# New keys and the last rows of the convolution: turned in 32 by 32 blocks by VectorE instead of by TensorE

### What does this kernel compute?

```python
hh, bg, cg, q, k, v, gc, ga = split_proj(h_p @ w_in[l])
yc, conv_p = conv_branch(hh, bg, cg, jnp.zeros(...), conv_w[l])
...
nk_p.append(k.reshape(k.shape[:3] + (2 * D_QK,)))   # (528, 8 heads, 128): the new keys, an output
nv_p.append(v)                                      # the new values, an output
nc_p.append(conv_p)                                 # last two rows of the short convolution's input
...                                                 # the same three for the 8 streams of 16 rows
```

### Which lines change?

`kT` is no longer turned by TensorE. Ahead of its part of unit v, VectorE turns it in blocks of 32 by 32 into `k_blocks`: partition 32a + r holds, for each block b of 32 tokens, the 32 features 32a to 32a + 31 of token 32b + r. A store of whole rows is then not possible from one partition, so ScalarE issues 12 stores for a head (4 groups of features, each prompt, streams and meta) in runs of 32 numbers (128 bytes) instead of 3 in runs of 128 numbers (512 bytes). They are issued after ScalarE's part of unit v, where its copies of the keys were. The last rows of the convolution are turned in one VectorE operation out of `u_last`, now 32 wide and cleared at the start, and stored by 8 issues instead of 2. The values are turned as before. Counts of semaphores follow; the rest of the diff only has those.

```diff
@@ -123,12 +123,12 @@
         h_buf, u_buf, conv = (lo_place(*x) for x in (("h_buf", [P, T], F32, at), ("u_buf", [P, T], F32, at + T), ("conv", [P, TOK], F32, at + 2 * T)))
         gate, kT = sb("gate", [P, 2, TOK]), sb("kT", [P, T])
         u_hist = sb("u_hist", [P, STREAMS, NEW + 2])
-        u_last = sb("u_last", [P, KT, 18])
+        u_last = sb("u_last", [P, KT, 32])
         hist_T = sb("hist_T", [P, KT, 19])
         taps = hist_T[:, :, 16:19]
         vT, qT = sb("vT", [P, T]), sb("qT", [P, TOK])
         q_maps = sb("q_maps", [P, STREAMS, 32])
-        k_rows, v_rows = sb("k_rows", [P, 6, P]), sb("v_rows", [P, 6, P])
+        k_blocks, v_rows = sb("k_blocks", [P, 21, 32]), sb("v_rows", [P, 6, P])
         prob = sb("prob", [P, 2, META + SEQ])
         mix = sb("mix", [P, 2, META + SEQ])
@@ -144,7 +144,7 @@
         x_rows.append(kcT[:, 0:D])
         meta_rows = kcT[0:META, D:2 * D]
         state_rows = mixT[0:20, 0:2, :].rearrange("p a b -> p (a b)")
-        last_rows = mixT[0:18, 0:2, :].rearrange("p a b -> p (a b)")
+        u_blocks = conv[:, TOK - 32 * KT:TOK].rearrange("p (k c) -> p k c", k=KT)
         gated = kT[:, 0:TOK]
         square, root, ones, eps, gain = sb("square", [P, TOK]), sb("root", [P, TOK]), sb("ones", [P, P]), sb("eps", [P, 1]), sb("gain", [P, 2])
...
@@ -175,9 +175,9 @@
-        fill_t = lambda i, n: 10 * i - 8 + n
+        fill_t = lambda i, n: 9 * i - 8 + n
         fill_o = lambda i, n: 7 * i - 7 + n
-        rows_t = lambda i, n: n if isinstance(i, int) and i == 0 else fill_t(i, T_ROWS + n)
+        rows_t = lambda i: 0 if isinstance(i, int) and i == 0 else fill_t(i, T_ROWS)
         fill_s = lambda i, n: 5 * (i - 1) + n
         T_SAMPLE, T_PROMPT, T_ROWS = 3, 4, 8
         O_TURN, O_ROWS, O_SAMPLE, O_PROMPT, O_NORM = 2, 3, 4, 5, 6
...
@@ -472,18 +473,17 @@
                     last = pe.matmul(bank_o[:, P * t:SEQ], v_rows[:, t, :], mixT[:, t, P * t:SEQ], start=False, stop=(t == QB - 1))
                 last.then_inc(s["o_full"], 1)
-            def turn_rows(i, n):
-                src, u = ((kT, 5), (vT, 6))[n]
+            def turn_rows(i):
                 for half in range(2):
-                    pe.wait_ge(evicted[half], NU * i + u + 1)
-                wait(pe, s["t_free"], rows_t(i, n))
+                    pe.wait_ge(evicted[half], NU * i + 7)
+                wait(pe, s["t_free"], rows_t(i))
                 for t in range(QB):
-                    last = pe.transpose(bank_t[:, P * t:P * (t + 1)], src[:, META + P * t:META + P * (t + 1)], ident)
+                    last = pe.transpose(bank_t[:, P * t:P * (t + 1)], vT[:, META + P * t:META + P * (t + 1)], ident)
                 last.then_inc(s["t_full"], 1)
-                wait(pe, s["r_free"], 2 * i + n)
-                pe.transpose(bank_r[:, 0:P], src[:, META + SEQ:T], ident)
-                pe.transpose(bank_r[0:32, P:2 * P], src[:, 0:32], ident).then_inc(s["r_full"], 1)
+                wait(pe, s["r_free"], i)
+                pe.transpose(bank_r[:, 0:P], vT[:, META + SEQ:T], ident)
+                pe.transpose(bank_r[0:32, P:2 * P], vT[:, 0:32], ident).then_inc(s["r_full"], 1)
             def sum_squares(i):
@@ -492,18 +492,7 @@
                 pe.matmul(bank_n, ones[:], square[:, SEQ:TOK], start=True, stop=True)
                 pe.matmul(bank_o[:], ones[:], square[:, 0:SEQ], start=True, stop=True).then_inc(s["o_full"], 1)
-            def turn_last():
-                pe.wait_ge(s["hist_ready"], KT)
-                for half in range(2):
-                    pe.wait_ge(evicted[half], NU * HEADS)
-                    for k in range(4):
-                        last = pe.transpose(bank_u[half][0:18, P * k:P * (k + 1)], u_last[:, 4 * half + k, :], ident)
-                last.then_inc(s["last_turned"], 1)
             def body(i, units, attend):
-                if not units:
-                    turn_last()
                 for u in range(NU):
                     if units:
                         unit(i, u, attend)
...
@@ -537,8 +525,8 @@
                             sum_squares(i)
                     if not units and u >= 6:
                         branch_product(0, u, u % 2, (lambda: prompt_values(i)) if u == 6 else None)
-                    if units and u >= 6:
-                        turn_rows(i, u - 6)
+                    if units and u == 7:
+                        turn_rows(i)
             turns(pe, body, lambda q, par, end: branch_product(1, 2 * q + par, par))
@@ -642,24 +630,32 @@
                 act.copy(ya[:, bass.ds(i - 1, 1), first:first + w].rearrange("p a t -> p (a t)"), bank_o[:, 0:w])
                 act.activation(square[:, first:first + w], bank_o[:, 0:w], ACT.Square).then_inc(s["o_free"], 1)
-            def take_rows(i, n):
-                if n == 0:
-                    wait(act, s["kv_stored"], 96 * i)
-                rows = (k_rows, v_rows)[n]
-                act.wait_ge(s["t_full"], rows_t(i, n) + 1)
-                act.copy(rows[:, 0:QB, :], bank_t[:].rearrange("p (t c) -> p t c", c=P)).then_inc(s["t_free"], 1)
-                act.wait_ge(s["r_full"], 2 * i + n + 1)
-                act.copy(rows[:, 4, :], bank_r[:, 0:P])
-                act.copy(rows[0:META, 5, :], bank_r[0:META, P:2 * P]).then_inc(s["r_free"], 1)
-                act.wait_ge(s["t_free"], rows_t(i, n) + 1)
-                act.wait_ge(s["r_free"], 2 * i + n + 1)
-                which = "kv"[n]
-                out = d["new_" + which + "_prompt"][0, 0, :, bass.ds(i, 1), :].rearrange("t a c -> t (a c)")
-                act.dma_start(out[0:META, :], rows[0:META, 5, :]).then_inc(s["kv_stored"], 16)
-                act.dma_start(out[META:META + SEQ, :].rearrange("(b p) c -> p b c", p=P), rows[:, 0:QB, :]).then_inc(s["kv_stored"], 16)
-                out = d["new_" + which + "_sample"][0, :, :, bass.ds(i, 1), :].rearrange("s q a c -> (s q) (a c)")
-                act.dma_start(out, rows[:, 4, :]).then_inc(s["kv_stored"], 16)
+            def take_rows(i):
+                wait(act, s["v_stored"], 48 * i)
+                act.wait_ge(s["t_full"], rows_t(i) + 1)
+                act.copy(v_rows[:, 0:QB, :], bank_t[:].rearrange("p (t c) -> p t c", c=P)).then_inc(s["t_free"], 1)
+                act.wait_ge(s["r_full"], i + 1)
+                act.copy(v_rows[:, 4, :], bank_r[:, 0:P])
+                act.copy(v_rows[0:META, 5, :], bank_r[0:META, P:2 * P]).then_inc(s["r_free"], 1)
+                act.wait_ge(s["t_free"], rows_t(i) + 1)
+                act.wait_ge(s["r_free"], i + 1)
+                out = d["new_v_prompt"][0, 0, :, bass.ds(i, 1), :].rearrange("t a c -> t (a c)")
+                act.dma_start(out[0:META, :], v_rows[0:META, 5, :]).then_inc(s["v_stored"], 16)
+                act.dma_start(out[META:META + SEQ, :].rearrange("(b p) c -> p b c", p=P), v_rows[:, 0:QB, :]).then_inc(s["v_stored"], 16)
+                out = d["new_v_sample"][0, :, :, bass.ds(i, 1), :].rearrange("s q a c -> (s q) (a c)")
+                act.dma_start(out, v_rows[:, 4, :]).then_inc(s["v_stored"], 16)
+            def store_k(i):
+                act.wait_ge(s["k_turned"], i + 1)
+                prompt = d["new_k_prompt"][0, 0, :, bass.ds(i, 1), :].rearrange("t a c -> t (a c)")
+                sample = d["new_k_sample"][0, :, :, bass.ds(i, 1), :].rearrange("s q a c -> (s q) (a c)")
+                for a in range(4):
+                    rows, cols = slice(32 * a, 32 * (a + 1)), slice(32 * a, 32 * (a + 1))
+                    act.dma_start(prompt[META:META + SEQ, cols].rearrange("(b r) c -> r b c", r=32), k_blocks[rows, 0:16, :]).then_inc(s["k_stored"], 16)
+                    act.dma_start(sample[:, cols].rearrange("(b r) c -> r b c", r=32), k_blocks[rows, 16:20, :]).then_inc(s["k_stored"], 16)
+                    act.dma_start(prompt[0:META, cols], k_blocks[32 * a:32 * a + META, 20, :]).then_inc(s["k_stored"], 16)
             def take_roots(i):
                 act.wait_ge(s["o_full"], fill_o(i, O_NORM) + 1)
@@ -669,18 +665,12 @@
                 act.activation(root[:, SEQ:TOK], bank_n, ACT.Sqrt, bias=eps[:, 0:1], scale=1.0 / P)
                 act.activation(root[:, 0:SEQ], bank_o[:], ACT.Sqrt, bias=eps[:, 0:1], scale=1.0 / P).then_inc(s["o_free"], 1)
-            def store_last():
+            def send_last():
                 act.wait_ge(s["last_turned"], 1)
-                act.wait_ge(s["o_full"], fill_o(HEADS - 1, O_PROMPT) + 1)
-                for half in range(2):
-                    last = act.copy(last_rows[:, 512 * half:512 * (half + 1)], bank_u[half][0:18, :])
-                last.then_inc(s["rows_copied"], 1)
-            def send_last():
-                act.wait_ge(s["rows_copied"], 1)
-                act.dma_start(d["new_conv_prompt"][0, 0], last_rows[0:2, :]).then_inc(s["last_stored"], 16)
-                act.dma_start(d["new_conv_sample"][0].rearrange("s j c -> (s j) c"), last_rows[2:18, :]).then_inc(s["last_stored"], 16)
```

(46 more changed lines are left out.)

### What does the profiler show before the change?

One profiled execution on the slowest core, in us unless ns is written; L12 is line 12 of the kernel. 1 busy time (PEld: TensorE's weight loads), 2 busy tenths in 40 slices (PEclk: granted clock), 3 DMA queues, 4 the chain that ended last, 5 costly groups with the idle time before them and its releaser, 6 DMA issues.

```text
span 1172.1 us, 20109 instructions
## 1 busy us (share of the span) xinstructions
PE 1148.9 (98%) x7145; PEld 1019.0 (87%) x7145; DVE 738.1 (63%) x1353; ACT 596.9 (51%) x1007; POOL 88.2 (8%) x91
## 2 busy tenths in 40 slices
PE   9999999999999999999999999999999999999996
PEld 8999999999999998999989999887888888878862
DVE  3326345365463653645555765667899999899945
ACT  3233343434434334343456743303788888888952
POOL 0000000000000000000000000011222222222113
PEclk9999999999999999999999999999999999999999
DMA  6623425315252152431623345823799999999926
GB/s 204 171 78 100 119 67 153 95 48 159 77 151 77 54 152 77 128 107 47 176 79 89 88 117 161 287 90 130 284 359 356 354 362 369 382 367 377 369 73 256
DMA packets 178484, 210.64 MB, mean 180 GB/s; under 512 B 14054, under 2 KB 141543, under 8 KB 178428
## 3 DMA queue, kind: packets, MB, share of 16 engines
q1 hardware_dynamic: 155440, 188.07, 48.4%
q10 hardware_dynamic: 13644, 10.77, 2.9%
q0 software_dynamic: 9344, 11.03, 2.7%
HBM read 200.19 MB, written 32.71 MB: 199 GB/s over the span
## 4 chain that ended last, share of the span: by engine, by line
PE 81%; DMA 6%; DVE 5%; ACT 3%; issue 2%; DVEq 1%; SPq 0%; ACTq 0%; POOLq 0%
PE bank_u L348 13%; PE bank_u L349 13%; PE bank_u L350 13%; DMA first_up<-in_w_gate_up 5%; PE banks L1578 3%; PE banks L1576 3%; PE banks L1577 3%; PE bank_u L364 3%; PE bank_u L365 3%; PE bank_u L366 3%; PE bank_s L452 2%; DVE w_lo_space L1712 2%; PE banks L1566 2%; PE banks L1601 2%; PE banks L1600 2%
## 5 line engine op out<-in xcount | busy, mean ns | idle before, releaser
L348 PE MATMUL bank_u<-x_hi,w_hi 128*128 128x320 f32 (+2 forms) x1024 | 326.0, 318 | 0.4 <-DVE x_lo L791 0.4
L349 PE MATMUL bank_u<-x_lo,w_hi 128*128 128x320 f32 (+2 forms) x1024 | 318.3, 311 | 0.0
L350 PE MATMUL bank_u<-x_hi,w_lo 128*128 128x320 f32 (+2 forms) x1024 | 317.1, 310 | 0.0
L348 PEld LDWEIGHTS bank_u<-x_hi,w_hi 128*128 128x128 f32 x1024 | 192.5, 188 | 8.5 <-issue 7.0
L349 PEld LDWEIGHTS bank_u<-x_lo,w_hi 128*128 128x128 f32 x1024 | 192.9, 188 | 0.0
L350 PEld LDWEIGHTS bank_u<-x_hi,w_lo 128*128 128x128 f32 x1024 | 192.8, 188 | 0.0
L786 DVE TENSOR_TENSOR w_lo<-w_raw,w_hi 128x1024 fp32r<-128x1024 f32 x80 | 97.8, 1222 | 114.5 <-ACT w_hi L552 113.8
L552 ACT CAST w_hi<-w_raw 128x1024 fp32r<-128x1024 f32 x80 | 83.5, 1043 | 41.9 <-issue 28.4
L1576 PE MATMUL banks<-w_hi_space,xT_hi 128*128 128x512 f32 x256 | 102.5, 400 | 0.0
L1578 PE MATMUL banks<-w_hi_space,xT_lo 128*128 128x512 f32 x256 | 99.9, 390 | 0.0
L1577 PE MATMUL banks<-w_lo_space,xT_hi 128*128 128x512 f32 x256 | 99.8, 390 | 0.0
(11 more groups left out here) (310 smaller groups left out, 2183.3 us busy)
## 6 DMA issues: line engine op xcount, KB each, us to landing
w_raw<-in_w_in SPq DMA_DIRECT2D x64, 512.0 KB, 4.1
first_up<-in_w_gate_up SPq DMA_DIRECT2D x16, 2048.0 KB, 12.4
second_up<-in_w_gate_up SPq DMA_DIRECT2D x16, 2048.0 KB, 12.4
first_down<-in_w_down SPq DMA_DIRECT2D x16, 1024.0 KB, 11.8
second_down<-in_w_down SPq DMA_DIRECT2D x16, 1024.0 KB, 11.5
k_cache<-in_cache_k SPq DMA_DIRECT2D x16, 512.0 KB
v_cache<-in_cache_v SPq DMA_DIRECT2D x16, 512.0 KB
w_raw<-in_w_branch SPq DMA_DIRECT2D x16, 512.0 KB, 4.4
```

The lines of the kernel that those rows point to most:

```text
L348: pe.matmul(out, w_hi[:, u % 2, k, :], x_hi[:, k, cols], start=(k == 0), stop=False)
L349: pe.matmul(out, w_hi[:, u % 2, k, :], x_lo[:, k, cols], start=False, stop=False)
L350: last = pe.matmul(out, w_lo[:, u % 2, k, :], x_hi[:, k, cols], start=False, stop=(k == KT - 1))
```

### What were the times without the change?

| what | value |
|---|---|
| time, median of 3 runs | 1175.37 us (1172.89 to 1176.09) |
| profiled execution: its time, its span | 1173.94 us, 1172.1 us |
| granted clock of TensorE, mean | 0.999 |
| PE busy in the span | 1148.9 us (98%), of that in 400 to 500 us 99.81 us |
| ACT busy, DVE busy in the span | 596.9 us (51%), 738.1 us (63%) |
| ACT w_hi cast, mean of one | 1043 ns (x80) |
| DVE w_lo subtraction, mean of one | 1222 ns (x80) |
| queue of ScalarE (q10) | 13644 packets, 10.77 MB, 2.9% of 16 engines |
| stores of new keys, each turn | 3 issues: 256 KB, 64 KB and 8 KB |

### Did it help?

Change in run time: +0.19%.

| kernel | median | against before |
|---|---|---|
| before, 20 runs | 1173.96 us | |
| with the change, 20 runs | 1176.10 us | ratio 1.0019, 95% interval 1.0010 to 1.0027 |

The change makes the kernel 2.2 us slower (0.0019 times 1174). The profiled execution with the change has a span of 1173.6 us (before: 1172.1) and a mean granted clock of 0.996 (before: 0.999).

A forecast was written before the change was run, and what follows sets the result against it. TensorE was taken to set the pace in the eight turns, busy 99.8 us of 100. The sum was 1175.4 + 2.4 (six turns' net loss) + 2 (blocking issues), giving 1180 us expected, range 1172 to 1192.

The forecast's parts named there:

- the mechanism: Between ScalarE's squares and its rounding of the next turn's first weights: twelve issues take 5.8 us, so TensorE waits about 1 us.
- the sign: Whole kernel: slower by over 0.3% had chance 0.58, within 0.3% 0.25, faster by over 0.3% 0.17.
- The saving of TensorE: In the eight turns: six transposes leave each turn, 0.57 us a turn, 4.6 us over eight turns.
- A wait that replaces the saving in the turns with attention: Six turns: about 1 us of wait for weights replaces 0.6 us saved, net loss 0.4 us each, 2.4 us in all.
- The first turn keeps its 0.6 us: First turn, without attention: the saving of 0.6 us on TensorE stays.
- An allowance of 2 us for issues that block: ScalarE's last issues might block 1 to 2 us a turn, 6 to 12 us more; weighed as 2 us over all.
- The eighth turn's tail nearly cancels: After the eighth turn: ScalarE's chain into the ninth comes some 1.2 us later; two copies falling away return 1 us.
- VectorE's transposes fit in: Ahead of VectorE's subtraction for unit q: its own transposes should fit into the 1.7 us it has there.
- The sum: Whole kernel: 1175.4 + 2.4 + 2, with 1180 us expected.
- up to 1 us for the convolution's transposes: On TensorE: the eight transposes of the convolution rows fall away, saving under 1 us more.

### Why was the prediction half right: the mechanism and the sign, not the size?

**The main cause.** The change is slower by 2.2 us because it replaces three copies and three store issues a head on ScalarE by twelve issues (6.15 us in a middle turn), ahead of the rounding of the next head's first weights, and TensorE then waits for those weights. With the stores issued by SyncE and all else left as changed, the kernel took 1167.8 us, ratio 0.9947 to the kernel before; with only the store issues of the kernel before cut from three to twelve it took 1184.9 us, ratio 1.0092. With an eighth of the pieces in the same twelve issues it took 1173.1 us, ratio 0.9983, and with no key stores at all 1168.4 us, ratio 0.9946. So ScalarE's time for the issues fell by 6% only with the pieces, but half of what the stores cost (0.37 of 0.73%) went with it, as only the end of that row outlasts TensorE's other work. The Trainium skill, "Perfetto Trace Analysis", section "DMA Optimizations", says that balancing transfers over the engines that can issue them may help where generating the descriptors is the bottleneck and not the transfer; moving the issues from ScalarE to SyncE agrees, by 0.72% of the time (0.9947 against 1.0019). A second part of the loss, by an estimate up to 0.9 us, may be the granted clock, which fell to 0.50 for 7 us in the ninth turn of the change's profile and was 0.9963 on average in its timed runs, against 0.9978 in 24 of the kernel before; no run separates it.

**The saving of TensorE: right.** I took 0.57 us a turn for the six key transposes. With the stores issued by SyncE, and as well with no key stores at all, a turn fell from 75.58 to 74.95 us, that is by 0.63 us.

**A wait that replaces the saving in the turns with attention: right in kind, too large.** I had 1 us of wait and a net loss of 0.4 us a turn. Measured were 0.54 us of later start, and 0.2 us more at the following cache transpose: 75.67 us a turn, a net loss of 0.09. The spacing of issues was near (0.51 us against my 0.48). The term that was mis-sized is the time at which the weights are ready, because of where the row of issues begins: I started it at the end of ScalarE's squares, but the first issue went out 0.22 us before the squares began (444.97 against 445.19). The rounding came 5.9 us after the start of the squares, not 6.6. I should have read it off the kernel before: its first store came behind copies whose results it stores, the new one has nothing to wait for on its own engine.

**The first turn keeps its 0.6 us: wrong, and the largest single miss.** The first unit of the second turn began 1.5 us later, measured from the first projection matmul (60.51 us after it instead of 59.00; with the stores issued by SyncE it was 58.36, so the saving was there). I reasoned that without attention nothing presses on ScalarE. In truth the lack of attention takes work from TensorE, which is what had hidden ScalarE's work: TensorE asked for the weights at 73.2 us, ScalarE's twelve issues ended near 73.0. Together the first two turns lost 2.2 us, of 2.7 us lost in all eight.

**An allowance of 2 us for issues that block: near in size by luck.** One issue took 1.69 us in the first turn and one 1.57 us in the second, against some 0.5 us for their neighbours, so 2.3 us of ScalarE's time. I had argued from the number of pieces that ScalarE hands over, in every turn, and sized it by the slower of two groups of SyncE's loads (median 1.04 us; the same line's loads of cached keys had 0.58). With an eighth of the pieces the long issues were still 1.27 and 1.33 us, and the six turns after them, with as many pieces, show none. What makes them long is open.

**The eighth turn's tail nearly cancels: right in kind, with the clock left out.** I had 1.2 us of delay against 1 us from two copies of ScalarE that fall away. The eighth turn cost 0.14 us and the ninth took 0.7 to 0.8 us less at full granted clock (77.03 us with few pieces and 77.18 us with no key stores, against 77.85 us before). In the traces TensorE's wait for `yc`, the output of the convolution branch, falls from 0.97 to 0.31 us there, and ScalarE's rounding of `yc` begins 3.7 and 3.9 us after the turn's first cache transpose instead of 4.7 us, which fits the copies; no run isolated them. The change's own profile does not show the gain: in it the granted clock was 0.50 for about 7 us, and the turn took 78.80 us. The prediction had nothing for this.

**VectorE's transposes fit in: right.** They took 0.84 and 0.17 us, and with the key stores left out TensorE had no wait for the next head's weights left. The Trainium skill, "VectorE: DVE Perf Modes", section "The three transpose paths", says that VectorE turns only blocks of 32 by 32. No run here tries a larger block; the kernel lays its keys out in such blocks, and the cost of the change is what that layout asks of the stores.

**The sum.** I forecast 4.6 us more and 2.2 were measured. The 4.6 us were 2.4 for six turns at 0.4 each and 2 for blocking issues, rounded up. In the profile the first turn lost 1.5 us, the second, where the other long issue lies, 0.5 us, the six after them together some 0.8 us; the ninth gives 0.7 to 0.8 us back at full clock and loses about 1.7 us where the clock falls. The sum also left out savings that the prediction itself named, the 0.6 us of the first turn and up to 1 us for the convolution's transposes. That the sign came out right is in part luck: the steady turns, from which I argued the loss, make only 0.09 us each, and the first turn, which I had as a gain, makes the most.

### What carries over to other kernels?

Count a transfer's issue as work of the engine that issues it, though it stands in no busy share: here 0.51 us each on ScalarE, and 0.48 us with an eighth of the pieces. Before making a store finer, look at what that engine does next, and who waits for it, in the turn with the least cover (first or last), not only in the middle one. If the issues must be many, put them on a queue whose next duty has slack: here it turned a loss of 0.19% into a gain of 0.53%.

### What did the runs show of the hardware?

- Pieces of 128 bytes instead of 512 cost the kernel nothing measurable when SyncE issued them: leaving all of them out gave ratio 0.9946, issuing them from SyncE 0.9947. The 64 KB prompt stores of the change landed in 1.9 us in the median, the 256 KB stores before, in pieces of 512 bytes, in 2.4 us; the DMA share was 0.61 while the twelve were issued (444.97 to 451.12 us). Stores of equal size in both piece lengths were not compared.
- With an eighth of the pieces an issue was shorter by at most 0.07 us: the stream stores had medians of 388 ns and 323 ns, the prompt stores 323 and 322. In a row in a middle turn they came every 0.51 and 0.48 us.
- ScalarE issued a store while its own arithmetic ahead of it was still running (444.97 us, between a copy from 444.70 for 0.59 us and the squares).
- In the ninth turn the granted clock fell from full to 0.50, that is from 2.4 to 1.2 GHz, for some 7 us after TensorE had waited for 2.4 us (the change), 1.6 us (stores by SyncE) and 2.0 us (before with twelve); it stayed at full in the profiles with waits of 2.0 us (few pieces), 1.6 us (no key stores) and 0.7 us (before). So the wait alone did not decide it. The turn was 1.6 to 2.1 us longer with the drop than without it where VectorE turned the convolution rows, and 0.9 us longer where TensorE did (78.76 against 77.85 us). How often the drop comes in the timed runs was not seen directly; their mean granted clock was 0.9963 with the change (20 runs) and 0.9978 in the kernel before (24 runs).
